# The gate stage in two blocks of 512 tokens, with its weights kept on chip

**Trace summary.** How to read it: one execution, slowest core, us unless ns; L and a number is a source line. 1 busy time by engine, 2 the same in 40 slices (tenths; PEclk the granted TensorE clock), 3 DMA queues, 4 the chain that set the end, 5 groups by cost and what they waited for, 6 DMA issues and landing times.

```text
span 2299.6 us, 30459 instructions; the slowest of 8 cores (2277.3 to 2299.6 us)
## 1 busy us (share of the span) xinstructions
PE 2019.4 (88%) x11704; PEld 1039.1 (45%) x11704; DVE 994.6 (43%) x1047; ACT 680.1 (30%) x855; POOL 205.8 (9%) x334
## 2 busy tenths in 40 slices
PE   3757988898788888888789999999999999999992
PEld 1423433465233333333356666456665466644440
DVE  4414201113554344333335666126663156644565
ACT  4015001110466444444343222002221022233441
POOL 0000000000000111111120000000000000000002
PEclk9778899999799998899899999999999999999996
DMA  8346542255400222222285444444444446444313
GB/s 204 54 106 155 94 89 51 48 100 104 154 1 1 38 46 37 37 47 37 37 137 95 80 75 71 78 82 74 75 76 74 80 74 109 73 73 78 70 32 146
DMA packets 58590, 177.74 MB, mean 77 GB/s; under 512 B 7504, under 2 KB 9808, under 8 KB 58320
## 3 DMA queue, kind: packets, MB, share of 16 engines
q0 software_dynamic: 37296, 133.97, 34.9%
q1 hardware_dynamic: 21152, 41.82, 5.8%
HBM read 295.03 MB, written 8.39 MB: 132 GB/s over the span
## 4 chain that ended last, share of the span: by engine, by line
PE 77%; DVE 8%; DMA 6%; issue 3%; SPq 3%; ACT 2%; DVEq 0%; POOL 0%; ACTq 0%; POOLq 0%
PE ps L333 77%; DVE big L947 4%; SPq L553 2%; DVE big L339 2%; ACT big L336 2%; DMA big<-xo 2%; DMA big<-xa 1%; DMA big<-wv 1%; DMA big<-wgv 1%; DVE big L348 1%; DVE big L342 1%; DMA big<-wup 1%; DVE big L351 1%; DMA big<-wo 0%; DVEq L170 0%
## 5 line engine op out<-in xcount | busy, mean ns | idle before, releaser
L333 PE MATMUL ps<-big 128*128 128x342 bf16 (+4 forms) x11704 | 2019.4, 339 | 242.8 <-DVE big L947 63.9
L333 PEld LDWEIGHTS ps<-big 128*128 128x128 bf16 (+2 forms) x11704 | 1039.1, 101 | 1221.5 <-issue 562.6
L336 ACT ACTIVATE big<-big 128x1024 f32<-128x1024 f32 (+10 forms) x413 | 370.1, 917 | 1040.4 <-DVE big L339 718.9
L336 ACT ACTIVATE big<-ps 128x684 bf16<-128x684 f32 x384 | 269.9, 739 | 304.5 <-PE ps L333 304.3
L342 DVE SCALAR_TENSOR_TENSOR big<-big 128x1024 f32<-128x1024 f32 (+2 forms) x226 | 254.2, 1125 | 173.5 <-ACT big L336 161.3
L339 DVE TENSOR_TENSOR big<-ps,big 128x1026 f32<-128x1026 f32 (+6 forms) x173 | 199.4, 1157 | 256.6 <-PE ps L333 186.8
L339 DVE TENSOR_TENSOR big<-big 128x1024 f32<-128x1024 f32 (+7 forms) x259 | 239.0, 926 | 126.1 <-ACT big L336 108.1
L339 DVE TENSOR_TENSOR big<-big,ps 128x342 f32<-128x342 f32 (+1 forms) x96 | 83.1, 866 | 291.1 <-PE ps L333 291.1
L947 DVE RECIPROCAL big<-ps 128x342 f32<-128x342 f32 x48 | 110.2, 2296 | 48.5 <-PE ps L333 48.5
L336 ACT ACTIVATE big<-ps,big 128x512 bf16<-128x512 f32 x50 | 34.2, 685 | 206.3 <-PE ps L333 206.3
L400 POOL DMA_DIRECT2D big<-wup x88 | 46.5, 528 | 540.0 <-PE ps L333 508.9
(11 more groups left out here) (26 smaller groups left out, 45.7 us busy)
## 6 DMA issues: line engine op xcount, KB each, us to landing
big<-wup POOLq DMA_DIRECT2D x88, 512.0 KB, 5.2
big<-wo POOLq DMA_DIRECT2D x48, 512.0 KB, 5.3
big<-wdn POOLq DMA_DIRECT2D x32, 480.0 KB, 5.0
big<-xa SPq DMA_DIRECT2D x18, 512.0 KB, 5.6
big<-xa SPq DMA_DIRECT2D x4, 2052.0 KB, 17.7
big<-xo SPq DMA_DIRECT2D x16, 512.0 KB, 5.6
big<-wk POOLq DMA_DIRECT2D x16, 512.0 KB, 14.0
big<-wv POOLq DMA_DIRECT2D x16, 512.0 KB, 7.0
```

The source lines that it names most:

```text
L333: P.op("pe", lambda e: e.matmul(out, lhsT=lhsT, rhs=rhs, start=start, stop=stop), reads=reads, writes=writes, inc=inc)
L336: P.op("act", lambda e: e.activation(out=out, in_=in_, func=func, **kw), reads=reads, writes=writes)
```

**Timings so far.**

| what | value |
|---|---|
| time, median of 3 runs | 2367.77 us (2297.34 to 2597.7) |
| the profiled execution's own time | 2301.15 us |
| its span, slowest core | 2299.6 us |
| TensorE (PE) busy | 2019.4 us, 88% of the span |
| VectorE (DVE) busy | 994.6 us, 43% |
| ScalarE (ACT) busy | 680.1 us, 30% |
| GpSimd (POOL) busy | 205.8 us, 9% |
| chain that ended last: PE, DVE, DMA | 77%, 8%, 6% |
| written to memory | 8.39 MB |

**Computes.**

```python
gate = jax.nn.sigmoid(rms_norm(h, g_ple[i]) @ w_ple_gate[i])   # 2048 x 2048 weights
h = h + (p[i] @ w_ple_up[i]) * gate                            # p has 256 features
return rms_norm(h, g_final)
```

**Modification.** The gate stage runs over two blocks of 512 tokens, each over all 16 feature tiles. Ten more weight slots are laid over the space of the MLP's activations, so that all 16 weight tiles stay on chip for both blocks. Each tile now takes one PSUM bank for the gate and one for the embedding, and four such pairs rotate. Squares, sums and norm factors are kept per block. The final multiply and store of tile j-2 of the first block is issued behind the work of tile j of the second block, on VectorE alone; those of the second block come at the end, on VectorE alone.

```diff
@@ -1157,50 +1157,88 @@
                 done_dn[0] += 1
 
 
-        gt = [V(Z4 + 12288 + i * 4096, F32, 1024) for i in range(4)]
+        gt = [V(Z4 + 12288 + i * 2048, F32, 512) for i in range(4)]
         R_gt = [Reg() for _ in range(4)]
         for r in R_gt:
             P.inherit(r, R_act[15:31])
 
-        def g2(ap):
-            return ap.rearrange("p (a b) -> p a b", a=2)
-
-        def full_rstd():
-            for bk in range(2):
-                b = 6 + bk
-                pe(ps[:, b, :], onesf, hac3[:, bk * 512:(bk + 1) * 512], True, True, [R_ta[0], R_c], [Rb[b]], True)
-                tsc(rffn[:, bk * 512:(bk + 1) * 512], ps[:, b, :], 1.0 / D, EPS, ALU.mult, ALU.add, [Rb[b]], [R_rf])
-            lnexp(rffn[:, 0:1024], R_rf)
-
+
+        for i in range(8):
+            sl = Slot(Z3 + 32832 + i * 4096 - 64)
+            P.inherit(sl.reg, R_act[0:15] + R_hg)
+            wfree.append(sl)
+        for i in range(2):
+            sl = Slot(Z4 + 20480 + i * 4096)
+            P.inherit(sl.reg, R_act[15:31])
+            wfree.append(sl)
+        pump()
+        wgs = take(16)
+
+        def blk_rstd(bk, b):
+            c0 = bk * 512
+            pe(ps[:, b, :], onesf, hac3[:, c0:c0 + 512], True, True, [R_hc[bk], R_c], [Rb[b]], True)
+            tsc(rffn[:, c0:c0 + 512], ps[:, b, :], 1.0 / D, EPS, ALU.mult, ALU.add, [Rb[b]], [R_rb[bk]])
+            lnexp(rffn[:, c0:c0 + 512], R_rb[bk])
+
+        R_hc = [Reg(), Reg()]
+        R_rb = [Reg(), Reg()]
+        R_hb = [[Reg() for _ in range(16)] for _ in range(2)]
+        R_s2 = [Reg() for _ in range(2)]
+        for bk in range(2):
+            R_hc[bk].w = R_ta[0].w
+            P.inherit(R_hc[bk], [R_ta[0]])
+            P.inherit(R_rb[bk], [R_rf])
+            P.inherit(R_s2[bk], R_hf)
+            for j in range(16):
+                R_hb[bk][j].w = R_h[j][0].w
+                P.inherit(R_hb[bk][j], [R_h[j][0]])
+        sqc = [V(ZT + i * 4128, F32, 512) for i in range(2)]
+        g_i = [0]
+
+        def final(bk, j, en):
+            c0 = bk * 512
+            hd = h[:, j, c0:c0 + 512]
+            tt(hd, hd, rffn[:, c0:c0 + 512], ALU.mult, [R_rb[bk]], [R_hb[bk][j]], en)
+            P.dma("sp", lambda e: e.dma_start(out=y_d[j, :, c0:c0 + 512], in_=hd), DS_y[j % 4], reads=[R_hb[bk][j]])
+
+        DS_y = [P.new_dsem() for _ in range(4)]
+        for bk in range(2):
+            c0 = bk * 512
+            for j in range(16):
+                wt = V(wgs[j].o, BF16, 16, 128)
+                s = g_i[0] % 4
+                g_i[0] += 1
+                ga, pb_ = 2 * s, 2 * s + 1
+                for kc in range(16):
+                    pe(ps[:, ga, :], wt[:, kc, :], xp[:, kc, c0:c0 + 512], kc == 0, kc == 15, [wgs[j].reg, R_xp[kc]], [Rb[ga]], kc == 15)
+                if j == 0 and bk == 0:
+                    blk_rstd(0, 6)
+                    blk_rstd(1, 7)
+                if j == 1 and bk == 1:
+                    blk_rstd(0, 7)
+                for kc in range(2):
+                    pe(ps[:, pb_, :], wpu[:, kc, j * 128:(j + 1) * 128], pTb[:, kc, c0:c0 + 512], kc == 0, kc == 1,
+                       [cr["pT"], cr["wpu"]], [Rb[pb_]], kc == 1)
+                t_, R_t = gt[s], R_gt[s]
+                tt(t_, ps[:, ga, :], rffn[:, c0:c0 + 512], ALU.mult, [Rb[ga], R_rb[bk]], [R_t])
+                act(t_, t_, AF.Sigmoid, [], [R_t])
+                tt(t_, ps[:, pb_, :], t_, ALU.mult, [Rb[pb_]], [R_t])
+                hd = h[:, j, c0:c0 + 512]
+                tt(hd, hd, t_, ALU.add, [R_t], [R_hb[bk][j]])
+                ac = hac3[:, c0:c0 + 512]
+                if j == 0:
+                    act(ac, hd, AF.Square, [R_hb[bk][j]], [R_hc[bk]])
+                else:
+                    act(sqc[j % 2], hd, AF.Square, [R_hb[bk][j]], [R_s2[j % 2]])
+                    tt(ac, ac, sqc[j % 2], ALU.add, [R_s2[j % 2]], [R_hc[bk]])
+                act(hd, hd, AF.Copy, [cr["gcols"]], [R_hb[bk][j]], scale=gcols[:, 3, j:j + 1])
+                if bk == 1 and j >= 2:
+                    final(0, j - 2, "dve")
+        final(0, 14, "dve")
+        final(0, 15, "dve")
+        blk_rstd(1, 0)
         for j in range(16):
-            (sl,) = take()
-            wt = V(sl.o, BF16, 16, 128)
-            s = j % 2
-            gb, pb_ = ((0, 1), (2, 3)) if s == 0 else ((4, 5), (6, 7))
-            for bk in range(2):
-                for kc in range(16):
-                    pe(ps[:, gb[bk], :], wt[:, kc, :], xp[:, kc, bk * 512:(bk + 1) * 512], kc == 0, kc == 15, [sl.reg, R_xp[kc]],
-                       [Rb[gb[bk]]], kc == 15)
-            release([sl])
-            if j == 0:
-                full_rstd()
-            for bk in range(2):
-                for kc in range(2):
-                    pe(ps[:, pb_[bk], :], wpu[:, kc, j * 128:(j + 1) * 128], pTb[:, kc, bk * 512:(bk + 1) * 512], kc == 0, kc == 1,
-                       [cr["pT"], cr["wpu"]], [Rb[pb_[bk]]], kc == 1)
-            t_, R_t = gt[s], R_gt[s]
-            tt(g2(t_), ps[:, gb[0]:gb[0] + 2, :], g2(rffn[:, 0:1024]), ALU.mult, [Rb[gb[0]], Rb[gb[1]], R_rf], [R_t])
-            act(t_, t_, AF.Sigmoid, [], [R_t])
-            tt(g2(t_), ps[:, pb_[0]:pb_[0] + 2, :], g2(t_), ALU.mult, [Rb[pb_[0]], Rb[pb_[1]]], [R_t])
-            hd = h[:, j, 0:1024]
-            tt(hd, hd, t_, ALU.add, [R_t], [R_h[j][0]])
-            sumsq(j)
-            act(hd, hd, AF.Copy, [cr["gcols"]], [R_h[j][0]], scale=gcols[:, 3, j:j + 1])
-        full_rstd()
-        for j in range(16):
-            hd = h[:, j, 0:1024]
-            tt(hd, hd, rffn[:, 0:1024], ALU.mult, [R_rf], [R_h[j][0]], "pool" if j % 3 == 2 else "dve")
-            P.dma("sp", lambda e: e.dma_start(out=y_d[j], in_=hd), P.new_dsem(), reads=[R_h[j][0]])
+            final(1, j, "dve")
         assert wuse[0] == len(WU) and wnext[0] == len(WU), (wuse[0], wnext[0], len(WU))
         P.barrier()
```

**Forecast.** VectorE's in-order chain, not TensorE's matmuls, was to pace the gate stage: first block to 2210, two tiles and norm factor to 2223, 14 tiles to 2298, second factor to 2304, 16 us of stores to 2320 us; range 2293 to 2362.

**Effect.** The edit hardly moved the run time (+0.47%).

The changed kernel is a little slower: 2309.71 us against 2301.77 us (medians of five executions each), a ratio of 1.0047 with a 95% interval of [1.0026, 1.0068]. The profiled execution took 2307.85 us with a span of 2306.3 us.

A forecast was written before the change was run, and what follows sets the result against it.

The forecast's parts named there:

- the step per tile: Gate stage: VectorE's serial chain per 512-column tile takes about 4.55 us against 3.84 us of matmuls; 5.3 us in block two.
- to the end of block one: Gate stage, first block: the first tile ends near 2142 us, then 15 tiles at 4.55 us bring 2210.
- two tiles and the norm factor between: Start of block two: two tiles and the first norm factor, about 4 us with its table loads, bring 2223 us.
- 14 tiles with a final multiply: Rest of block two: a final multiply joins each chain, so 14 tiles at 5.3 us bring 2298 us.
- the second norm factor: After block two's tiles: the second norm factor takes 6 us, to 2304 us.
- last multiplies and stores: Tail: the remaining 4.2 MB of stores go at the rate of before, 266 GB/s, in 16 us, ending at 2320.
- the placing itself: Tail to second block: the first 512 tokens' final multiplies and stores move out of the tail; 49 us of tail become 22.
- The feared clock: Second block: waiting TensorE is granted the half clock, 7.7 us a tile, end near 2360; slower by over 2%: chance 0.16.

**Why the prediction was right in its cause and too high in its size.**

**The main cause, shown.** The prediction was 2320 us; measured were 2309.71 us, against 2301.77 before. The change cuts the vector work of the gate stage from 1024 columns to 512 at a time. On an in-order VectorE that work is one chain per tile with two waits for ScalarE: 7.43 us at 1024 columns, under 7.67 us of matmuls, but 4.44 us at 512, over the 3.84 us of matmuls of half a tile's tokens. So the stage went from TensorE's pace to that of VectorE's chain. With the halving alone, put into the kernel before, that kernel took 1.0087 times as long. With the changed kernel's operations in an order that fills the waits it took 0.992 times as long as the kernel before, 28 us less than the changed kernel by the spans (2306.3 and 2278.1), with no operation removed.

**Right: the cause and the side.** The prediction said that VectorE, in program order, would pace the stage, and that the longer stage would eat the shorter tail. Measured, with the tail counted from the start of the last addition of squares, the tail lost 20.8 us, the stage before it gained 32.3, and the kernel is 0.47% slower, well within 2%. The prediction's own figures, 47 us more of stage and 27 less of tail, divide the time elsewhere: before at TensorE's last matmul (2250.7), after at VectorE's last addition of squares (done at 2285.3). Divided like that, the stage gained 39.4 and the tail lost 27.9 us. So the tail was right, and the stage was put 7.6 us too high.

**Too high by 8.5 us: the step per tile.** From the start of the stage (the down projection's last addition on VectorE) to the end, the slowest core took 174.0 us before. The prediction gave 194 after the change (2126 to 2320), 20 more; the trace has 185.5, which is 11.5 more. By the prediction's terms, the trace divided at 2203.1, 2215.3, 2285.3 and 2291.1 us:

| term | forecast, us | measured, us |
|---|---|---|
| to the end of block one | 84 | 82.3 |
| two tiles and the norm factor between | 13 | 12.2 |
| 14 tiles with a final multiply | 75 | 70.0 |
| the second norm factor | 6 | 5.8 |
| last multiplies and stores | 16 | 15.2 |

The mis-sized term is the step per tile, most of all in the 14 tiles at 5.3 us: the step there is 5.04, and they took 70.0 us instead of 75. The prediction charged each of a tile's operations in full (0.69 us on VectorE, 0.63 on ScalarE) with a handoff of about 0.1 us behind it, six in all: 4.55 us by its text, though its terms add up to 4.62. The trace has five such handoffs, of 0.10 us each. In place of the sixth there is an overlap: the next tile's first multiply doesn't need the addition right before it, and starts at 2185.30 us, 0.08 before that addition's end (2184.69 and 0.69). That makes 4.44. For the same reason the final multiply, listed with 0.69 us and charged with 0.75 by the step from 4.55 to 5.3, adds only 0.60 (5.04 - 4.44): 16 of them in a row take 9.72 us, 0.61 each. Over a stage of 32 tiles a tenth of a microsecond a tile is over a quarter of the net effect of 11.5. The prediction also took the slowest core's start of before (2126) for the start after the change, where it was 2120.8: the time of the whole kernel holds that difference too, and only 185.5 against 174.0 us compares the stage.

**Right in size, wrong in reason: the stores.** The last stores were to take 16 us at the rate of before, 266 GB/s, and took 15.2. But 266 GB/s was no limit of the stores; it was a mean over two stretches. Windows of the kernel before, then of the changed one (the last two numbers are the busy share of the DMA engines and GB/s):

```profile
2270.00:2282.00 12.00, 0.00 (x0) 0.00 (x0) 12.00 (x5) 0.00 (x0) 12.00 (x5) 0.50 0.62 248
2285.00:2295.00 10.00, 0.00 (x0) 0.00 (x0) 4.37 (x4) 0.00 (x0) 0.00 (x0) 0.50 1.02 403
```

```profile
2294.00:2302.00 8.00, 0.00 (x0) 0.00 (x0) 6.83 (x12) 0.00 (x0) 0.00 (x0) 0.50 1.02 381
```

While VectorE and GpSimd shared the multiplies, the stores got 248 GB/s at a share of 0.62, and 403 at a share of 1.02 afterwards. In the changed kernel the multiplies come fast enough that the share is 1.02 from 2294 to 2302 us, at 381 GB/s; VectorE is done at 2300.8, 5.5 us before the end. By these shares the stores themselves set the end there, at a higher rate than forecast. That 15.2 us lies near the forecast 16 is in part luck: the bytes move in about 11.3 us (2292.5 to 2303.8), and the rest is a start 1.4 us behind the first multiply and 2.5 us from the last bytes to the end, which the prediction didn't count.

**Nearly nothing: the placing itself.** The prediction listed moved multiplies and stores as what the tail would lose. With the first block's final multiplies and stores put back behind the second block, and nothing else, the kernel took 1.0054 times the time of before, against 1.0047 with them placed: 8.4 us more of tail, 8.0 us less of stage. What was placed under the matmuls ran on the engine that had become the bottleneck there.

**The feared clock.** The prediction's way to be slower by over 2% was that TensorE, waiting for VectorE a quarter of the time, would be granted half its clock through the second block. It wasn't so here. From 2245 to 2266 us, where TensorE did wait for VectorE about 1 us in each tile, the granted clock was 1.00:

```profile
2245.00:2266.00 21.00, 16.94 (x76) 6.91 (x74) 13.97 (x22) 7.96 (x13) 0.00 (x0) 1.00 0.13 51
```

The mean was lower where TensorE had stopped for longer: 0.81 from 2186 to 2204 (a stop of 8.5 us at the end of the first block) and 0.73 from 2255 to 2285 (its last matmul of the stage was done 19 us before VectorE's last addition of squares began). VectorE set the pace in both. A mark of the lower clock on VectorE's path is the second norm factor, whose two matmul records took 1126 ns each at a granted clock of 0.50, where such a record took 611 at the start of the stage; VectorE stood idle for 0.49 us before that factor. The tail of the kernel before had four such records, 1094 ns each, at the same clock. The late weights (12 loads, a median of 18.5 us to landing) aren't in TensorE's waits at all.

**What to carry to other kernels.**

Before a tile is halved, work out the dependent chain on the engines beside the matmuls, not their busy share: with handoffs and waits, VectorE paced this stage at about 65% busy (19.45 us of 30). Then either keep the chain under the matmuls, or issue the first steps of the next tile ahead of the rest of this one; with two PSUM banks a tile and four sets, that order, with the final multiply put into the wait for the square, was worth 29 us of stage. And moving work under another stage pays only if the engine that does the work has slack there: 8 us were saved behind and 8 us paid in front.

**What the runs showed that was not expected.**

Sharing the last multiplies with GpSimd made them longer. In the kernel before, 11 multiplies of 1024 columns on VectorE took 22.62 us while GpSimd did 5. With all of them on VectorE, as 32 multiplies of 512 columns, the same data took 19.34 us. Groups of VectorE of the kernel before, in the stretch where GpSimd works too, 2266 to 2283, and of the changed kernel from 2291 to 2301, where it doesn't:

```profile
L339 DVE TENSOR_TENSOR big<-big 128x1024 f32<-128x1024 f32 x6 | 16.9, 2890 | 3.7 <-ACT big L336 3.7
```

```profile
L339 DVE TENSOR_TENSOR big<-big 128x512 f32<-128x512 f32 x16 | 9.7, 691 | 2.8 <-ACT big L336 2.8
```

Beside GpSimd a multiply of 1024 columns took 2.89 us on VectorE. GpSimd's last one ended at 2282.6 us; from 2284 to 2290 VectorE's last five took 1.21 each, with the stores running on:

```profile
L339 DVE TENSOR_TENSOR big<-big 128x1024 f32<-128x1024 f32 x5 | 5.8, 1212 | 0.0
```

So part of the tail's 20.8 us came from leaving GpSimd out; how much wasn't tried by itself. The Trainium skill, page "SBUF — State Buffer", section "Who interferes with whom", says that a VectorE instruction with two inputs in SBUF contends with a GpSimd instruction that reads SBUF. The trace agrees: both inputs of these multiplies lie in SBUF, and 2.89 us is 1.68 more than 1.21.

The time of an operation has a part that doesn't shrink with its columns: 0.69 us at 512 columns and 1.23 at 1024 (in the stage) leave 0.15 us at no columns at all, by a straight line. The Trainium skill, page "VectorE: DVE Perf Modes", section "The TRN2 errata — SBUF-src ops pay a fixed extra latency per instruction", gives (N + 151) / 0.96 ns for the float32 addition of two tensors, and 691 ns for N = 512. The trace agrees for multiplies of that shape, with a mean of 691 ns over the 16 of the changed kernel above.
